# Forgetting attention on one core: query tiles of a head in falling order, causal mask added on DVE to the key bias

**Profiler page.** One profiled execution on the slowest core, in us unless ns is written; L12 is line 12 of the kernel. 1 busy time (PEld: TensorE's weight loads), 2 busy tenths in 40 slices (PEclk: granted clock), 3 DMA queues, 4 the chain that ended last, 5 costly groups with the idle time before them and its releaser, 6 DMA issues. The chain is left out here.

```text
span 1274.1 us, 17885 instructions
## 1 busy us (share of the span) xinstructions
PE 1183.7 (93%) x6157; PEld 916.9 (72%) x6157; DVE 879.2 (69%) x1117; ACT 740.4 (58%) x890; POOL 81.7 (6%) x135
## 2 busy tenths in 40 slices
PE   5999999999999995999669999999999999999975
PEld 3898799789879973788546766676667666676642
DVE  7445635654563554666578888988898888988836
ACT  7354444444444534422267877777777777777724
POOL 0021020011100000011200000000000000000013
PEclk9999999999999997899879999999999999999988
DMA  6145253344431001764379999999999999999928
GB/s 185 51 117 131 78 141 89 91 116 115 117 81 50 5 14 41 262 264 170 127 259 382 396 386 391 391 407 391 392 389 401 397 391 389 395 406 389 390 86 344
DMA packets 86215, 306.31 MB, mean 240 GB/s; under 512 B 14664, under 2 KB 39240, under 8 KB 61600
## 3 DMA queue, kind: packets, MB, share of 16 engines
q1 hardware_dynamic: 67680, 241.83, 50.1%
q0 software_dynamic: 11328, 38.80, 11.1%
q10 hardware_dynamic: 7168, 25.17, 5.9%
HBM read 254.36 MB, written 51.41 MB: 240 GB/s over the span
## 5 line engine op out<-in xcount | busy, mean ns | idle before, releaser
L1502 DVE TENSOR_TENSOR m_wl<-raw,m_wh 128x2048 fp32r<-128x2048 f32 x192 | 437.2, 2290 | 74.9 <-ACT m_wh L1375 72.4
L1375 ACT ACTIVATE m_wh<-raw 128x2048 fp32r<-128x2048 f32 x192 | 368.0, 1918 | 129.8 <-PE m_py L131 50.6
L129 PE MATMUL m_pg<-m_wh,m_xh 128*96 128x512 f32 x256 | 104.2, 407 | 6.4 <-DVE m_xl L1506 5.1
L143 PE MATMUL a_pj<-zl,a_wh 128*128 128x348 f32 (+1 forms) x416 | 109.9, 355 | 0.0
L143 PE MATMUL a_pj<-zh,a_wh 128*128 128x348 f32 (+1 forms) x416 | 109.4, 353 | 0.2 <-DVE a_wl L506 0.2
L143 PE MATMUL a_pj<-zh,a_wl 128*128 128x348 f32 (+1 forms) x416 | 108.4, 351 | 0.0
L129 PE MATMUL m_py<-m_wh,m_hh 128*96 128x512 f32 x256 | 102.5, 400 | 2.3 <-DVE m_hl L1531 2.3
L129 PE MATMUL m_pu<-m_wh,m_xh 128*96 128x512 f32 x256 | 102.7, 401 | 0.0
L131 PE MATMUL m_pg<-m_wh,m_xl 128*96 128x512 f32 x256 | 101.7, 397 | 0.0
L130 PE MATMUL m_pg<-m_wl,m_xh 128*96 128x512 f32 x256 | 101.5, 396 | 0.0
L131 PE MATMUL m_pu<-m_wh,m_xl 128*96 128x512 f32 x256 | 101.1, 395 | 0.0
(11 more groups left out here) (245 smaller groups left out, 2134.4 us busy)
## 6 DMA issues: line engine op xcount, KB each, us to landing
raw<-in_w_gate_dram SPq DMA_DIRECT2D x64, 1024.0 KB, 9.8
raw<-in_w_up_dram SPq DMA_DIRECT2D x64, 1024.0 KB, 9.1
raw<-in_w_down_dram SPq DMA_DIRECT2D x64, 1024.0 KB, 8.6
xrows<-a_kl POOLq DMA_DIRECT2D x51, 256.0 KB, 4.9
a_raw<-in_w_in_dram SPq DMA_DIRECT2D x24, 512.0 KB, 4.0
m_xg<-xrows ACTq DMA_DIRECT2D x32, 384.0 KB, 8.2
yrows<-m_ys ACTq DMA_DIRECT2D x32, 384.0 KB, 6.9
yrows<-a_kl POOLq DMA_DIRECT2D x33, 256.0 KB, 4.9
```

The source lines that it names most:

```text
L129: nc.tensor.matmul(out, xh, wh, start=first, stop=False)
L143: mm = nc.tensor.matmul(out, w[:, k, 0:m], z[:, k, at:at + n], start=n_pass == 0, stop=n_pass == PASSES - 1)
L1375: nc.scalar.activation(wh[s][:], raw[j][:], ACT.Copy).then_inc(S["w_hi"], 1)
L1502: nc.vector.tensor_tensor(wl[s][:], raw[j][:], wh[s][:].bitcast(F32), ALU.subtract).then_inc(S["w_lo"], 1)
```

**Starting point.**

| | before |
|---|---|
| time, median of 3 runs | 1276.28 us (1275.79 to 1276.94) |
| profiled execution: its time, its span | 1275.88 us, 1274.1 us |
| PE busy in the span | 1183.7 us (93%) |
| DVE busy | 879.2 us (69%) |
| ACT busy | 740.4 us (58%) |
| chain that ended last | PE 45%, every other engine 1% or less |
| one pass of the pair loop (a pair of heads) | 113 us |
| maximum and sum of bias at width 1040, on DVE | 1222 ns |
| end of the last tile's maximum of one head to the first tile's of the next, on DVE | 219.68 to 224.06 us, of which 0.71 us idle for the bias load |

**Computes.**

```python
def forgetting_attention(q, k, v, f_logit):
    ...
    log_f = jax.nn.log_sigmoid(f_logit)
    cum = jnp.cumsum(log_f, axis=1).transpose(0, 2, 1)
    def block(args):
        qi, ci, pi = args
        s = jnp.einsum('bhqd,bkhd->bhqk', qi, k, preferred_element_type=jnp.float32) * scale
        s = s + ci[..., None] - cum[:, :, None, :]
        s = jnp.where(pos[None, :] <= pi[:, None], s, -jnp.inf)
        p = jax.nn.softmax(s, axis=-1)
        return jnp.einsum('bhqk,bkhd->bqhd', p.astype(v.dtype), v)
```

**Patch.** The tiles of a head come in falling order (`QT`), 7 to 0. The mask of a tile's own keys is added on DVE to `cb` in place, for the next tile right after the maximum of this one, and for a head's first tile after the bias has landed; since the keys of tile q lie beyond the width of every later tile, nothing is taken back. The mask products on PE and the two tiles that they read are gone. With the order, the 16 meta keys of two tiles are now turned with the even tile (the second of its two), and the pieces of projection per step are cut anew.

```diff
@@ def tile_groups(i):
-    if i % 2:
+    if i % 2 == 0:
         if len(groups[-1]) <= 2:
             groups[-1].append("meta")
@@ def mixers(...):
-    GR = [tile_groups(i) for i in range(NT)] * 2
     STEPS = 2 * NT
+    QT = [NT - 1 - s % NT for s in range(STEPS)]
+    GR = [tile_groups(q) for q in QT]
-    cuts = [(0, 8, 12, 16, 20, PASSES)] + [(0, 5, 10, 15, 20, PASSES)] * 2
+    cuts = [(0, 10, 13, 19, 22, PASSES), (0, 5, 10, 15, 20, PASSES), (0, 6, 10, 14, 19, PASSES)]
...
@@ act, softmax(s)
-                        w = width(s % NT)
+                        w, at = width(QT[s]), s // NT * NT + QT[s]
...
-                                             accum_out=den[:, s:s + 1]).then_inc(S["probs"], 1)
+                                             accum_out=den[:, at:at + 1]).then_inc(S["probs"], 1)
@@ dve
+                    def mask(q):
+                        own = slice(width(q) - P, width(q))
+                        link(nc.vector.tensor_tensor(cb[:, own], cb[:, own], c.maskneg[:], ALU.add))
...
-                            h, w = s // NT, width(s % NT)
+                            h, w = s // NT, width(QT[s])
                             dve.wait_ge(S["scored"], i * STEPS + (s + 1))
                             if s % NT == 0:
                                 dve.wait_ge(S["cb_in"], i * 32 + (16 * h + 16))
+                                mask(QT[s])
...
                             nc.vector.tensor_scalar(ntop[:, s:s + 1], top[:, s:s + 1], -1.0, None,
                                                     ALU.mult).then_inc(S["topped"], 1)
+                            if QT[s] > 0:
+                                mask(QT[s] - 1)
...
-                            at = (g % (NPV // 2)) * 2 * P
+                            at = QT[2 * g + 1] * P
@@ pe
-                    h, q = s // NT, s % NT
+                    h, q = s // NT, QT[s]
...
-                        a = max(at, w - P)
-                        if a < at + n:
-                            mm = nc.tensor.matmul(ps[:, a:at + n], ident_r[:], mask_r[:, a - (w - P):at + n - (w - P)],
-                                                  start=False, stop=True, skip_group_check=True)
                     mm.then_inc(S["scored"], 1)
...
-                        cuts = [a, b - 2, b, b] if s == 0 else [a, a, a + 3, b] if n >= 2 else [a, a + 2 * ahead, b, b]
+                        cuts = [a, b - 4, b, b] if s == 0 else [a, a, min(a + 3, b), b] if n >= 2 else [a, a + 2 * ahead, b, b]
...
-                            h, ga = g // (NPV // 2), g % (NPV // 2)
+                            h, ga = g // (NPV // 2), QT[2 * g + 1] // 2
...
-                                        for b, probs in enumerate((meta_probs[:], tp[1][:, 0:META])):
+                                        for b, probs in enumerate((tp[1][:, 0:META], meta_probs[:])):
```

More of the change, by code:

```diff
@@ L195, in mixers @@
         kl = c.sb(ctx, "a_kl", [P, 2, LP], F32R)
-        ident_r = c.sb(ctx, "a_ident_r", [P, P], F32R)
-        mask_r = c.sb(ctx, "a_mask_r", [P, P], F32R)
         v2 = c.sb(ctx, "a_v2", [P, NT + 1, 2, P], F32R)
@@ L225, in mixers @@
                  "rden_done", "spread", "meta_kept", "o_scaled", "squared", "averaged", "rooted", "mixed", "cb_in", "taps_in",
-                 "x_copied", "u_done", "gated", "c_squared", "c_averaged", "c_rooted", "c_ln", "o_ln", "masks_made", "blanks_made", "v_chunks", "own", "passed")
+                 "x_copied", "u_done", "gated", "c_squared", "c_averaged", "c_rooted", "c_ln", "o_ln", "blanks_made", "v_chunks", "own", "passed")
         S = {n: c.sem("a_" + n) for n in names}
@@ L347, in _ @@
                 nc.scalar.preload_act_table_set(LN_AND_EXP)
-                nc.scalar.activation(ident_r[:], c.ident[:], ACT.Copy).then_inc(S["masks_made"], 1)
-                nc.scalar.activation(mask_r[:], c.maskneg[:], ACT.Copy).then_inc(S["masks_made"], 1)
                 def split_high(i, t):
@@ L458, in pair @@
                                 act.wait_ge(S["turned"], i * NGR + (n + 1))
-                                cols = slice((r % 2) * P, (r % 2) * P + P)
+                                cols = slice((QT[r] % 2) * P, (QT[r] % 2) * P + P)
                                 tiles = [kt for kt in group if kt != "meta"]
@@ L681, in _ @@
                 with dve.Fori(0, PAIRS - 1) as i:
-                    chain.enter(i, STEPS + 5)
+                    chain.enter(i, 2 * STEPS + 5)
                     pair(i, False)
@@ L711, in tile @@
                         mm.then_inc(S["projected"], 1)
-                pe.wait_ge(S["masks_made"], 2)
                 pe.wait_ge(S["blanks_made"], 7)
```

**Predicted.** The prediction took TensorE to bound the kernel where the change acts, with additions nearly all in DVE's idle time. Its terms, 6 + 5 - 1.5 = 9.5 us off 1276.3, gave 1266.8 us, range 1260.5 to 1272.5.

**Effect.** The kernel now needs 1.5% more time.

The changed kernel took 1295.72 us (median of 4 runs, 1290.74 to 1300.27) against 1276.03 us, a ratio of 1.0154 with a 95% interval of 1.0115 to 1.0193: slower, where 1266.8 us had been forecast. Its profiled execution took 1296.5 us, with a span of 1294.7 us.

A forecast was written before the change was run, and what follows sets the result against it.

The forecast's parts named there:

- 6 us for the products: Head-pair loop on TensorE: removing the 80 mask products, at 0.06 to 0.11 us each, saves about 6 us.
- 5 us for the order at the end of the last pair: End of last pair: narrow last tiles remove most TensorE waits for low halves, and separated work moves under projection; about 5 us.
- counter-term of 1.5 us: Start of each of 8 heads: the widest tile stands before the first transpose, costing 0.2 us a head, 1.5 us.
- The feared place: Bias load at the head change: the likeliest seat of over 3 us more TensorE waiting in every pair.
- The strongest rival: Every pair: wide first tiles and additions before low halves add over 3 us of TensorE waits; about 1280 us, chance 0.06.

**Why the prediction was wrong.**

The change took a mask product off PE (TensorE) in every tile, put an addition on DVE (VectorE) in its place, and turned the tiles of a head from rising to falling width. Forecast was a gain: 6 us for the products, 5 us for the order at the end of the last pair, 1.5 us against it, 1266.8 us in all. Measured were 1295.72 us. The step that failed is the counter-term of 1.5 us: it put the additions at nothing, as work in DVE's idle time, and the order at 0.2 us a head. The runs show 3.0 to 3.1 us a pass (two heads) for the additions and 3.6 to 4.2 us a pass for the order.

**What bounds the stage.** It was said that PE bounds the pair loop, busy for 109.95 of 113 us, and that work on DVE, busy for 58.75 us, costs only where PE waits for it. That is true as it stands. The error was to take DVE's idle 54 us for room. PE, ACT and DVE hand one PSUM bank round in every group of transposes, as the turned probabilities are split into a high and a low half: PE turns, ACT copies the high half, DVE subtracts the low half, and only then may PE turn the next group. In a pass of the kernel before, 18.5 us of DVE's recorded waits are for ACT's high halves and 6.3 us for PE's scores, on this loop; an instruction more on DVE at these places makes the loop longer and doesn't fill a hole. The others, 7.8 us for the key halves among them, lie mostly at the pair's start, its end and the sums of values. The Trainium skill, page "Perfetto Trace Analysis", section Matmuls, advises to rotate independent groups through different PSUM banks so that their evacuation overlaps with the next group's products. No run here tries a second bank; with the one, the traces show PE's waits to turn the next group behind a low-half subtraction, from 60 to 525 us, as 13.7 us before and 23.9 us after.

**Main cause, first half: the additions.** They were priced under 0.29 us each, under 18 us in all (64 times 287 ns is 18.4), and nearly free. Their busy time was about right, 283 ns and 18.1 us. But each is followed by a wait for its own end, 0.40 us in all from its start to the next subtraction, 6.4 us a pass for 16 of them, and about half of that reached PE: 3.1 us a pass falling, 3.0 us rising. In the falling order the 64 additions moved the start of the output projection from 515.0 to 527.1 us; in the rising order, without mask products in either kernel, from 502.9 to 515.9 us, and the time from 1271.78 to 1283.59 us. So the cost belongs to the additions and not to their meeting with the order. Moving them behind the subtractions of their step gave back only 0.5 us a pass, so their place within a step is not the main cause. That it is their length on DVE's chain, wait included, is read from the trace; no run had the additions without the wait, or on another engine.

**Main cause, second half: the order.** The prediction gave 0.2 us for each of 8 heads, 1.5 us in all, for the wide tile at the head's start. With the order alone turned, and the mask left on PE, a pass took 116.1 instead of 112.5 us and the kernel 1284.3 against 1277.4 us; without a mask in either order a pass took 115.3 instead of 111.2 us, and the output projection moved from 502.9 to 515.0 us. The feared place, the bias load at the change of heads, had no part: from step 6 to step 9 of the second pass (a step is one tile, 8 begins the second head) PE shows no recorded wait with the order alone turned.

The loss comes inside the heads. In the second pass, 3.2 of 3.5 us lie between a tile's last mask product and PE's next instruction, mostly a transpose or a value product that needs a low half from DVE, and 2.7 of them in the first head. There the scores of the next tile are what covers the split of the last group, and in the falling order they are those of a narrower tile. In step 5 the cover was 0.5 us and PE then waited for 0.83 us; before, with 1.34 us of cover in the matching place, it didn't wait. Of that difference 0.56 us is a projection pass, which the new cuts (the pieces of projection given to each step) had taken away. With the old cuts it was back and the wait was 0.35 us, yet a pass was 0.5 us longer, as waits came at other steps. So the narrower cover is what the rows suggest, and no run isolated it. Without the convolution's three tap instructions on DVE the loss was 3.0 instead of 3.6 us a pass.

**The mask products' removal, 6 us.** Right. In the rising order, with nothing else changed, it brought the kernel from 1277.38 to 1271.78 us and a pass from 112.5 to 111.2 us.

**The uncovered end of the last pair, 5 us.** The net gain did not come; the size is right only by reckoning. With the order alone turned, the last pass became 1.4 us shorter (97.5 to 96.1 us) while each of the others became 3.6 us longer. If it would have lost as much without its end, the end has given 5.0 us, and 4.3 to 4.4 us in the two other pairs of kernels that differ by the order. The four waits for low halves at the end, 5.6 us, did become one of 1.26 us. But other waits grew, and over the whole last pass PE's recorded waits, up to the one for the output projection, fell only from 9.5 to 9.1 us. Part of the gain is the clock, which the prediction didn't speak of. In the kernel before it fell to half at 485.6 us, after two waits of 1.48 and 1.26 us; with the order alone turned it fell only at 507.9 us, after one of 3.13 us for ACT (first before, then order alone; span, then PE's busy time):

```profile
485.60:495.90 10.30, 6.95 (x19) 4.04 (x20) 3.11 (x7) 3.00 (x5) 0.00 (x0) 0.50 0.01 2
507.90:511.30 3.40, 3.37 (x4) 0.76 (x3) 1.03 (x2) 1.56 (x3) 0.00 (x0) 0.50 0.00 0
```

```profile
491.54 3.62 PE L755 MATMUL a_s<-v_u,blkavg 128*128 128x512 f32 x4
```

These four products of the kernel before take 1.96 us in the falling order, at full clock. If half of the busy time at half clock is loss, it was 3.5 us before and 1.7 us with the order alone turned: an estimate of 1.8 us for the clock's share in the 5.0 us. And what the same exchange of cover costs in the three other passes was not looked for.

**The sum.** At the output projection: minus 7.6 us for the products, plus 13.0 for the additions, plus 11.2 for the order on top of both (515.9 to 527.1), 16.6 us. The 11.2 us are 12.6 us in three passes less 0.2 us in the last and 1.2 us of an earlier start; such starts differ by up to 2.1 us from run to run. The strongest rival named the right mechanism, additions ahead of the low halves and over 3 us more of waits in every pair, though with the change of heads as its seat, and got a chance of 0.06.

**Recorded idle time understates.** A second pass of the changed kernel is 5.7 us longer than before and has 1.4 us less of mask products, but PE's recorded idle time grew by 5.7 us only (2.9 to 8.6). The rest shows in no gap. With the order alone turned, the value product at 209.64 us begins 0.42 us after a mask product that is recorded as 0.27 us long; before, such a step takes 0.06 to 0.11 us at most places. The Trainium skill, page "Perfetto Trace Analysis", section "Tensor Engine Instruction (MATMUL, LD_WEIGHTS)", says that the end of a PE instruction is estimated from its size; the trace agrees, in that recorded ends overlap the next starts (0.43 us long from 217.63, the next product at 217.90).

**What to carry to other kernels.**

Before work moves from a busy engine to an idle one, look whether the idle engine's pauses end in waits for the busy one on a loop that both share: there each 0.4 us more of the idle engine can cost half of that, as it did here 64 times over. When the order of unequal tiles is turned, ask of each wait what lies between the release and the need, tile by tile; that the sum of the work stays the same says nothing. A gain seen at the uncovered end of a loop can be paid for in all passes if the cover comes out of their steps: here some 5 us once, against 3.6 us a pass.

**What the runs showed of the hardware.**

A 128x128 addition in place on DVE, all in SBUF, took 283 ns, and 0.40 to 0.45 us from its start to that of the next instruction, which waited for its semaphore; where nothing was waited for, the next one began some 0.1 us before the recorded end (0.43 us long from 255.79, the next at 256.13). A 128x16 copy took 0.17 us, and the maximum behind it started 0.36 us after it: on this chain the small instructions cost by their number. From start to start a mask product of 16 columns held PE for 0.11 us and one of 128 columns for 0.06 us at most places; all 80 together were worth 5.6 us of the kernel's time. Four 512-column averaging products took 1.96 us at full clock and 3.62 us at half. Whether two stretches of 3.4 us at half clock came within the expert products or not made 581.2 to 581.7 or 583.8 to 584.1 us of them, in kernels with either order of tiles.
